# Chunked delta rule on eight cores: the next chunk's keys and decays stand inside the present chunk's inverse, in PSUM banks of their own

### Which function is being tuned?

```python
qkv = silu(causal_depthwise_conv(qkv, conv_w))          # 4 taps
qf, kf = l2norm(q) * G_DK ** -0.5, l2norm(k)
g = cumsum(log_a)                                       # in each chunk
decay = exp(where(incl, g_i - g_j, -inf))
lmat = where(strict, (k_i . k_j) * beta_i * decay, 0)
u, w = solve(lmat + I, [v * beta, k * beta * exp(g)])   # unit lower triangular
aqk = (q_i . k_j) * decay
def step(s, ...):                                       # chunk after chunk
    v_new = u - w @ s
    o = (q * exp(g)) @ s + aqk @ v_new
    s = s * exp(g_last) + (k * exp(g_last - g)).T @ v_new
```

### What was edited?

Stages of the next chunk are placed between levels of the present chunk's inverse (v after level 1, k after level 2, q after level 3 of chunk 3, d after level 4), in banks 2 and 3, which the folds and the attention also use. ACT now sums the squares of the keys and queries (`accum_out`), makes the triangles of log decays in one tile `tri_one` for both groups, multiplies the decays by rho and scales the state. DVE fuses stage s's scaling and sum, adds the state's increment only in stage y1 of the next chunk, and takes the queries' convolution over from POOL. The table of shares of side work is new, and a block of side work is placed when half of it fits the share.

```diff
-WHICH_BANK = {"k": 0, "q": 1, "v": 0, "d": 1, "g": 0, "w": 1, "y": 1, "z": 0,
-              "s": 0, "p": 1, "r": 0, "o": 1, "t": 0, "f": 1}
+WHICH_BANK = {"k": 0, "d": 1, "g": 1, "y": 1, "z": 0, "s": 0, "p": 1, "r": 0, "o": 1, "t": 0, "f": 1}
+ASIDE = {"v": (0, LAST), "k": (2, LAST), "q": (LAST, LAST), "d": (1, LAST), "w": (LAST, LAST)}
+
+
+def bank_of(stage, n, g):
+
+    first, last = ASIDE.get(stage, (NCH, NCH))
+    return 2 + g if first <= n <= last else 4 + g + 2 * WHICH_BANK[stage[0]]
 
 
...
     for n in range(NCH):
-        own = n == LAST
-        stages += [("g", n)] + [("w", n)] * own
+        stages.append(("g", n))
+        aside = {1: ["v"], 2: ["k"], 4: ["d"]} if n else {}
+        if n == LAST - 1:
+            aside[3] = ["q"]
+        elif n == LAST:
+            aside = {1: ["v"], 2: ["w"]}
         for level in range(1, levels_of(n)):
             stages += [(f"y{level}", n), (f"z{level}", n)]
-        stages += [("s", n) if n else ("v", n), ("p", n)]
-        if own:
-            stages += [("r", n), ("o", n), ("f", n)]
-        else:
-            stages += [("k", n + 1)] + [("q", n + 1)] * (n + 1 == LAST) + [("v", n + 1), ("d", n + 1), ("t", n)]
+            stages += [(stage, n if stage in "vw" else n + 1) for stage in aside.get(level, ())]
+        stages += [("s", n)] if n else [("k", 1), ("v", 0), ("d", 1)]
+        stages += [("p", n)] + [("r", n), ("o", n), ("f", n)] * (n == LAST) + [("t", n)] * (n < LAST)
     return [(stage, n, g) for stage, n in stages for g in range(2)]
 
 
 
-BEHIND = {"k": (2, 4), "q": (2, 2), "v": (3, 3), "d": (2, 3), "g": (12, 15), "w": (0, 8), "y": (0, 0), "z": (0, 7.5),
-          "s": (5, 5), "p": (3, 3), "t": (9, 12), "r": (0, 10), "o": (20, 30), "f": (0, 4)}
-BEHIND_META = {"v": (1.5, 8), "p": (1.7, 1.7), "t": (7, 12)}
+BEHIND = {"g": (0, 3.5), "y1": (2.5, 0), "z1": (0, 0), "v": (0, 0.3), "z2": (0, 0), "k": (0, 1), "w": (0, 1.3),
+          "z3": (0, 1.3), "z4": (0, 0), "d": (0, 1), "z5": (0, 1.3), "s": (0, 1.3), "p": (0, 1), "o": (1, 3)}
+BEHIND_LAST = {"z4": (0, 1), "r": (0, 1)}
+BEHIND_META = {"v": (0, 0.5), "d": (0, 0.8), "p": (0.3, 0.5), "t": (0.3, 0)}
 
 BUSY_MIX, BUSY_NORM = 6, 10
...
     ahead = [step for _, step in side].index(("colend", B_AKV + FIRST_COLS - 1)) + 1
-    todo += [step for _, step in side[:ahead]]
+    todo += [("delta", *at) for at in order[:2]] + [step for _, step in side[:ahead]]
+    order = order[2:]
     side = side[ahead:]
     total = sum(cost for cost, _ in side)
-    shares = np.cumsum([(BEHIND if n else BEHIND_META)[stage[0]][g] for stage, n, g in order])
+    shares = np.cumsum([behind(*at) for at in order])
     spent = 0
     for m, at in enumerate(order):
         todo.append(("delta", *at))
-        while side and spent + side[0][0] <= total * shares[m] / shares[-1]:
+        while side and spent + side[0][0] / 2 <= total * shares[m] / shares[-1]:
             spent += side[0][0]
...
                 if kind == "d":
-                    pe.wait_ge(tri_ready, 2 * n + g + 1)
-                    nc.tensor.matmul(bank4(key, c, c), cst[:c, C_GT, :c], heads(tri_la, g, c, c),
+                    if n:
+                        pe.wait_ge(tri_one_ready, 2 * (n - 1) + g + 1)
+                    else:
+                        pe.wait_ge(tri_ready, g + 1)
+                    nc.tensor.matmul(bank4(key, c, c), cst[:c, C_GT, :c], tri_one[:] if n else heads(tri_la, g, c, c),
                                      start=True, stop=True).then_inc(filled[bank], 1)
...
 
+            def decay_triangles(n, g):
+
+                for j in range(4):
+                    ins = nc.scalar.activation(tri_one[:, j, :], cst[:, C_INCL, :], ACT.Copy,
+                                               scale=la[:, n, 4 * g + j:4 * g + j + 1])
+                ins.then_inc(tri_one_ready, 1)
+
...
                                              scale=eg[:c, n, 1, 4 * g + j:4 * g + j + 1])
-                    nc.scalar.activation(heads(ksq, g, c, P), bank4(key, c, P), ACT.Square).then_inc(taken[bank], 1)
+                    if n:
+                        act.wait_ge(rho_ready[g], n)
+                        act.wait_ge(knorm_ready[g], n)
+                    for j in range(4):
+                        ins = nc.scalar.activation(bank4(key, c, P)[:, j], bank4(key, c, P)[:, j], ACT.Square,
+                                                   accum_out=kss[:c, g, j:j + 1])
+                    ins.then_inc(taken[bank], 1)
+                    if n and g:
+                        decay_triangles(n, 0)
                 elif kind == "v":
                     wait_filled(act, *key)
                     act.wait_ge(knorm_ready[g], n + 1)
                     ins.then_inc(taken[bank], 1)
                 elif kind == "q":
                     wait_filled(act, *key)
-                    nc.scalar.activation(own_rows(qsq, g), own_bank(key), ACT.Square).then_inc(taken[bank], 1)
+                    for j in range(4):
+                        ins = nc.scalar.activation(own_bank(key)[:, j], own_bank(key)[:, j], ACT.Square,
+                                                   accum_out=qss[OROWS, g, j:j + 1])
+                    ins.then_inc(taken[bank], 1)
                 elif kind == "d":
                     wait_filled(act, *key)
+                    if n:
+                        wait_taken(act, "g", n - 1, g)
                     nc.scalar.activation(heads(dec, g, c, c), bank4(key, c, c), ACT.Exp).then_inc(taken[bank], 1)
+                    if n and g == 0:
+                        decay_triangles(n, 1)
+                    for half_ in range(2) if n and g else ():
+                        wait_taken(act, "d", n, half_)
+                        act.wait_ge(rho_ready[half_], n + 1)
+                        for j in range(4):
+                            ins = nc.scalar.activation(dec[:, half_, j, :], dec[:, half_, j, :], ACT.Copy,
+                                                       scale=rho[:, n % 2, half_, j:j + 1])
+                        ins.then_inc(dec_ready[half_], 1)
+                elif kind == "s" and n < LAST:
+                    wait_filled(act, *key)
+                    for h in range(4 * g, 4 * g + 4):
+                        ins = nc.scalar.activation(state[:, h, :], state[:, h, :], ACT.Copy,
+                                                   scale=eg[:, n, 2, h:h + 1])
+                    ins.then_inc(state_scaled[g], 1)
                 elif stage_ == f"y{LEVELS - 1}":
 
                     wait_filled(act, *key)
...
                 tt = nc.vector.tensor_tensor
-                if kind == "k":
+                if stage_ == "k" and n == 0:
                     step_la = per_head(la[:c, n, hs], c, c)
-                    tell(tt(heads(tri_la, g, c, c), over_heads(C_INCL, c), step_la, ALU.mult), tri_ready, 2 * n + g + 1)
-                    wait_taken(dve, *key)
-                    step(nc.vector.tensor_reduce(kss[:c, g, :], heads(ksq, g, c, P), AX_X, ALU.add))
-                    tell(nc.vector.tensor_scalar(kss[:c, g, :], kss[:c, g, :], NORM_EPS, None, ALU.add),
-                         kss_ready[g], n + 1)
-                    step(nc.vector.reciprocal(rk2[:c, g, :], kss[:c, g, :]))
-                    step(tt(rho[:c, g, :], rk2[:c, g, :], beta[:c, n, hs], ALU.mult))
-                elif kind == "q":
-                    wait_taken(dve, *key)
-                    step(nc.vector.tensor_reduce(qss[OROWS, g, :], own_rows(qsq, g), AX_X, ALU.add))
-                    tell(nc.vector.tensor_scalar(qss[OROWS, g, :], qss[OROWS, g, :], NORM_EPS, None, ALU.add),
-                         qss_ready[g], 1)
+                    tell(tt(heads(tri_la, g, c, c), over_heads(C_INCL, c), step_la, ALU.mult), tri_ready, g + 1)
                 elif kind == "g":
                     wait_filled(dve, *key)
+                    if n:
+                        dve.wait_ge(dec_ready[g], n)
                     take(tt(heads(U, g, c, c), bank4(key, c, c), heads(dec, g, c, c), ALU.mult), *key)
-                    if n == LAST:
-                        step(tt(heads(U, g, c, c), heads(U, g, c, c), per_head(rho[:c, g, :], c, c), ALU.mult))
-                    if n in (1, LAST):
+                    if n == 1:
                         step(nc.vector.memset(XT[CORE:, g, :, :CORE], 0.0))
                     to, w = turned(n, 1), min(c, CORE)
...
-                    step(tt(heads(dec, g, c, c), heads(dec, g, c, c), by, ALU.mult))
+                    key_norms(n, g)
+                    if n == LAST:
+                        wait_taken(dve, "q", n, g)
+                        tell(nc.vector.tensor_scalar(qss[OROWS, g, :], qss[OROWS, g, :], NORM_EPS, None, ALU.add),
+                             qss_ready[g], 1)
+                    elif n == 0:
+                        wait_taken(dve, *key)
+                        by = per_head(rho[:c, 0, g, :], c, c)
+                        step(tt(heads(dec, g, c, c), heads(dec, g, c, c), by, ALU.mult))
```

(130 more changed lines are left out.)

4 lines of the change are left out of this document (1 added, 3 removed).

### What does the profiler show before the change?

The page is one execution under the profiler, slowest core; times in us unless marked ns, Lnnn a source line. Parts: engine busy times, 40 slices in busy tenths (PEclk is TensorE's granted clock), DMA queues, the critical chain, the costliest instruction groups (busy, mean ns, idle before and its releaser), DMA issues.

```text
span 472.6 us, 9114 instructions; the slowest of 8 cores (458.4 to 472.6 us)
## 1 busy us (share of the span) xinstructions
PE 425.1 (90%) x3739; PEld 309.2 (65%) x3739; DVE 268.1 (57%) x551; ACT 140.7 (30%) x295; POOL 27.0 (6%) x32
## 2 busy tenths in 40 slices
PE   7888999999999986989779989999999888999983
PEld 3888999988998775888646466665766325333420
DVE  4877656677557576757635786579667613000002
ACT  3656835382325551033001510252111000110100
POOL 0000000010000100001600100030000100000000
PEclk9999979999999797999879999899999989999997
DMA  7873312221214131144899963185756999999991
GB/s 202 243 265 112 91 46 90 90 89 46 72 64 140 49 111 58 48 127 132 268 324 274 278 206 124 57 243 137 256 169 167 326 271 338 326 333 335 328 308 28
DMA packets 24314, 84.72 MB, mean 179 GB/s; under 512 B 2817, under 2 KB 3201, under 8 KB 24273
## 3 DMA queue, kind: packets, MB, share of 16 engines
q1 hardware_dynamic: 24274, 84.15, 56.8%
HBM read 83.61 MB, written 0.26 MB: 177 GB/s over the span
## 4 chain that ended last, share of the span: by engine, by line
PE 58%; issue 19%; DVE 14%; ACT 5%; DMA 1%; POOL 1%; SPq 0%; POOLq 0%; DVEq 0%; ACTq 0%
PE ps L789 20%; PE ps L970 11%; PE ps L846 10%; PE ps L1003 7%; PE ps L816 1%; DMA xin<-in_xseq 1%; PE ps L983 1%; DVE Y L1511 1%; DVE cacc L1455 1%; PE ps L912 1%; ACT ktok L1188 1%; PE ps L883 1%; PE ps L928 1%; DVE U L1504 1%; DVE xin L1374 1%
## 5 line engine op out<-in xcount | busy, mean ns | idle before, releaser
L789 PE MATMUL ps<-hT,whi 128*128 128x264 f32 x544 | 105.0, 293 | 3.3 <-DVE low_wst L1421 1.7
L789 PEld LDWEIGHTS ps<-hT,whi 128*128 128x128 f32 x544 | 85.7, 192 | 4.8 <-issue 2.2
L789 PE MATMUL ps<-hT,low_wst 128*128 128x264 f32 x272 | 78.2, 287 | 0.0
L789 PEld LDWEIGHTS ps<-hT,low_wst 128*128 128x128 f32 x272 | 52.2, 192 | 0.0
L1455 DVE SCALAR_TENSOR_TENSOR cacc<-cbuf,col,cacc 128x528 f32<-128x528 f32 x48 | 36.9, 769 | 1.7
L1421 DVE TENSOR_TENSOR low_wst<-wst,whi 128x1024 fp32r<-128x1024 f32 x29 | 35.2, 1221 | 3.4 <-ACT whi L1124 3.2
L970 PEld LDWEIGHTS ps<-X,U 64*64 64x64 f32 (+1 forms) x672 | 24.6, 145 | 16.1 <-issue 14.8
L970 PE MATMUL ps<-X,U 64*64 64x64 f32 (+1 forms) x672 | 28.3, 233 | 7.1 <-DVE X L1513 6.8
L816 PE MATMUL ps<-hT,whi 128*128 128x256 f32 (+1 forms) x96 | 29.9, 337 | 0.9 <-ACT cbuf L1158 0.9
L1124 ACT ACTIVATE whi<-wst 128x1024 fp32r<-128x1024 f32 x29 | 30.2, 1051 | 0.0
L970 PE MATMUL ps<-Y 64*64 64x64 f32 x512 | 21.6, 239 | 6.6 <-issue 6.2
(11 more groups left out here) (277 smaller groups left out, 694.2 us busy)
## 6 DMA issues: line engine op xcount, KB each, us to landing
wst<-in_wstream SPq DMA_DIRECT2D x68, 512.0 KB, 6.1
more_h<-in_wstream SPq DMA_DIRECT2D x25, 512.0 KB, 10.0
more_kv<-in_wstream SPq DMA_DIRECT2D x22, 512.0 KB, 11.0
more_whi<-in_wstream SPq DMA_DIRECT2D x18, 512.0 KB, 17.5
more_work<-in_wstream SPq DMA_DIRECT2D x8, 512.0 KB, 15.8
more_att<-in_wstream SPq DMA_DIRECT2D x6, 512.0 KB, 13.9
more_ktok<-in_wstream SPq DMA_DIRECT2D x4, 512.0 KB, 13.1
xin<-in_xseq SPq DMA_DIRECT2D x3, 512.0 KB, 8.9
```

What stands on the lines that cost most here:

```text
L789: mm = nc.tensor.matmul(dst, w, v[:, k, at:at + n], start=start and m == 0, stop=stop and m == 2)
```

### What were the times without the change?

| | |
|---|---|
| median of 3 runs | 483.74 us (483.5 to 486.09) |
| the profiled execution: its time | 474.42 us |
| its span, slowest core (core 7) | 472.6 us |
| spans of the eight cores | 458.4 to 472.6 us |
| mean granted TensorE clock, core 7 | 0.954 |
| busy in the span: PE, DVE, ACT, POOL | 425.1, 268.1, 140.7, 27.0 us |
| read from HBM by core 7 | 83.61 MB |

### What was predicted before the run?

TensorE was taken to bound the kernel, its matmuls unchanged. From 483.7 us, less 7.5 for waits and 3 for clock, plus 6.5 for added waits, came 479.7 us, with a range of 472 to 487.

### Faster or slower?

Slower: a run takes 6.3% more time than it did.

| | before | changed |
|---|---|---|
| median of 4 runs | 484.91 us (483.5 to 490.45) | 508.72 us (502.36 to 517.74) |
| ratio, with its 95% interval | | 1.0628 (1.0535 to 1.0722) |
| profiled execution, first trace: span, slowest core | 472.6 us | 505.7 us |
| mean granted clock, median of the cores, first trace | 0.957 | 0.897 |

What follows compares the result with a forecast made beforehand.

Steps and rivals of the forecast that it cites:

- what the delta rule wins or loses reaches the end: After the last chunk remaining weights are streamed with PE nearly always busy, so the delta rule's gain should reach the end.
- The wait at the decays: Between the two decay matmuls PE waits for ACT's exponential and four scaled copies: about 1.7 us, 6.8 in four chunks, say 5.5.
- for what DVE would have taken anyway: At the decays, a little of the 6.8 us was time DVE would have taken anyway, so 5.5 us was counted.
- Folds and attention share banks 2 and 3, and less side work at the end: 1 us: Banks 2 and 3 shared with turned keys, and less side work behind the last stage, cost 1 us more.
- What was to be had, 7.5 of 8.8 us.: PE's waits for DVE at the inverse's start, 6.2 us, and turned keys' waits for banks, 2.6 us: 7.5 of 8.8 go.
- the 9.0 us of "issue" waits: PE's 9.0 us of "issue" waits have no releaser and stay.
- About half of the lost clock comes back, 3 us: Behind the pauses, clocks of 0.66 and 0.74 lose 3.4 and 2.6 us; shorter pauses return about half, 3 us.
- The strongest way to the other side: Whole decay pause per chunk, about 1 us bank wait in each, clock falling: -7.5 + 6.8 + 4, 487 us; slower given 0.26.

### Why was the prediction wrong?

**The main cause.** The change gave TensorE more new waits than it took away. From the same chip and session, the median span of the cores went from 465.9 to 491.0 us; by medians 14.6 us of it are idle time of TensorE (44.9 to 59.5). Three things make the idle time: one tile of triangles for both groups of heads, where the new table of side work puts the attention's steps, and ACT's longer work on chunk 1's keys. With two tiles of triangles, the old shares of side work, and chunk 1's triangles and sums back on DVE, the idle time was 45.2 us, that of the kernel before, and the time 1.25% above it where the changed kernel's was 6.3% above. Another 9.4 us are the same matmuls at a lower granted clock (0.967 to 0.933; busy time 421.4 to 430.8). The three edits gave back about 3 us of these (427.6 us on the six cores without a long stretch at 0.79), so the cause of most of this part is not shown.

**That what the delta rule wins or loses reaches the end** held: the 14.6 us of idle time lost in it stand in the whole span.

**The wait at the decays** was forecast rightly. One tile of triangles serves both groups of heads, so the second decay matmul waits for ACT's exponential and four scaled copies. The prediction had 1.7 us in each of four chunks; it was 2.1, 8.0 in all. To take this down to 5.5 "for what DVE would have taken anyway" was wrong by 2.5. With a second tile alone the idle time was 6.3 us less.

**"Folds and attention share banks 2 and 3, and less side work at the end: 1 us"** is the term that was mis-sized most. The attention's waits are 11.2 us: 6.9 for probabilities (longest 4.4), 2.3 for aqT, 2.0 for a bank with squared keys. Only the last is a wait for a shared bank. The attention's steps ride behind blocks of side work, and the new table puts six blocks at the start of the inverse in chunks 3 and 4, where the old one had three, and that is where DVE is busiest with U, X and Y. So scores, maximum, exponential and turn, a chain over three engines, come within a few blocks. Part of the chain after, 306 to 345 us (start, us, what), where DVE first works off the inverse of both groups and only then comes to the scores:

```profile
337.91 0.70 DVE U L1554
...
340.00 0.46 DVE X L1561
340.48 0.47 DVE sc L1753
340.97 0.46 DVE amax L1754
...
341.65 0.91 ACT prob L1317 x4
...
343.46 0.41 ACT prob L1325
343.91 0.48 PE ps L1056
```

PE stands at L1056 until 343.9. I had read the table as shares of filler and not looked at what stands in the filler. With the old shares alone, stages and banks as changed, 0.8 us of these waits was left, and idle time fell by 6.3 us; against that stood 5.1 us of waits for X at the start of the inverse, so the new table did serve its purpose there.

**Chunk 1's start** was not in the sum at all. The keys of chunk 1 now stand ahead of the first column tiles, and ACT works in order: copies, squares with sums, triangles, and only then the column tile for which PE waits. The timeline after (start, us, engine and line; in brackets the idle time before, and its releaser):

```profile
151.69 1.12 ACT L1219 ACTIVATE ktok<-ps,eg 128x128 f32<-128x128 f32 x4
...
155.94 1.29 ACT L1205 ACTIVATE tri_one<-cst,la 128x128 f32<-128x128 f32 x4
157.11 0.39 ACT L1274 ACTIVATE akT<-ps,col 128x144 f32<-128x144 f32 x1
...
157.98 0.37 PE L840 MATMUL ps<-hT,whi 128*128 128x288 f32 x1 [4.42 <-DVE akT L1699]
...
160.67 2.08 PE L955 MATMUL ps<-tri_one,cst 128*128 128x512 f32 x2 [1.92 <-ACT vtok L1234]
...
164.83 2.05 PE L955 MATMUL ps<-tri_one,cst 128*128 128x512 f32 x2 [2.08 <-ACT tri_one L1205]
```

8.4 us of waits within 12 us. The decay matmuls take 2.05 us here and 1.07 in chunk 2: 1.2 GHz here, 2.4 there. With chunk 1's triangles and sums on DVE, idle time fell by 4.7 us, and the clock from 147 to 190 us rose from 0.68 to 0.83. With chunk 1's keys merely put later, idle time rose by 5.5 us: ACT's longer work costs in either place, and more in the later one.

**What was to be had, 7.5 of 8.8 us.** The 2.6 us that turned keys waited for banks did go. Of the 6.2 us at the starts of the inverses none is left as a wait for X, but 3.3 us of waits for the state (core 1 after, 2.0 in three waits and 1.3 in one) are new, since the deferred sum stands in stage y1. So 5.5 us were won, not 7.5. Against that, the 9.0 us of "issue" waits in the inverse were to stay, and fell to 3.7 (core 1 after, 3.2 and 0.5); why was not tried.

**"About half of the lost clock comes back, 3 us"** had the sign wrong: it cost 9.4 us more. The loss itself was taken a little large: 3.4 and 2.6 us count all of two stretches of 10 us, of which PE was busy for 7.98 and 8.91, which makes 2.7 and 2.3. The reasoning (the clock falls behind pauses) stood up in part. With chunk 1's triangles and sums back on DVE, pauses and low clock went together. But with a second tile, the old table and chunk 1's keys late, a pause of 4.8 us before chunk 1's decays was the same on two cores and brought both to 1.2 GHz, and from 170 to 180 us, behind it, one had a clock of 0.50 and the other of 1.00. So the same pause has no fixed price. The Trainium skill, "TensorE: Matmul & The Clock Gate", section "HAM oscillation", says of a matmul kernel that each wait long enough to throttle the engine makes the work behind it start at half rate; the two durations of the decay matmul, 2.05 and 1.07 us, agree.

**The strongest way to the other side**, 487 us, named the pause at the decays, waits for shared banks and the clock. It had the first nearly whole, 6.8 us for 8.0, and the clock at 4 us for 9.4; of the other waits only 2.0 us are for a shared bank, and chunk 1's start was not in it.

**What stays open.** With the second tile, the old shares, and chunk 1's triangles and sums back on DVE together, the kernel has the idle time of the kernel before, and its clock is still 0.944 for 0.967. On the six cores without a long stretch at 0.79 that is 6.2 us of busy time, about what it takes longer. From 147 to 190 us its clock is 0.76 for 0.88, so part of the loss lies there. Why waits of the same sum leave a lower clock is not known. Nor was a table tried that spreads the attention but fills the start of the inverse, which may be what the placing needs to win.

### What carries over to other kernels?

When stages move in a kernel whose engines go through one list in order, write down for each engine what now stands ahead of each thing that the bounding engine waits for; the busy shares (DVE 49%, ACT 35% here) do not show it. A table of filler also places whatever rides on the filler, and a chain over three engines needs its steps apart. And split a span into idle time and work divided by clock: the first repeats to some microseconds, and it tells whether causes add up: here 17.3 us one by one and 14.3 together. Do not count the clock as won back with the waits before a run shows it.

### What did the runs show of the hardware?

ACT's squares with a sum for each head had no price in the forecast. Two of the costly groups after, by shape (busy us, mean ns of one | idle before):

```profile
L1225 ACT ACTIVATE ps<-ps 128x128 f32<-128x128 f32 x32 | 9.0, 291 | 2.1 <-PE ps L1007 2.1
L1225 ACT ACTIVATION_READ_ACCUMULATOR ps<-ps 128x1 f32 x32 | 6.7, 210 | 0.0
```

and the squares before:

```profile
L1190 ACT ACTIVATE Y<-ps 128x512 f32<-128x512 f32 x8 | 4.9, 627 | 0.7 <-PE ps L983 0.7
```

Each sum brings a second instruction of 0.21 us that reads the accumulator, which is nowhere in the source. The first four heads of chunk 1 took 1.24 us with their reads (152.68 to 153.92 us), where one operation over all four took 0.63. In all, the moves between the engines made ACT busy 34 us longer and DVE 21 us shorter.

How long the low clock behind a pause lasts differs between cores of one trace. With a second tile of triangles, the old table and chunk 1's keys late, PE waited 4.8 us on cores 2 and 4 alike, the matmuls right behind took 2.04 us on both, and the granted clock from 170 to 180 us was 0.50 on core 2 and 1.00 on core 4.
